# Hybrid decoder layer on eight cores: near bias rows of 3 KB, rotated tokens, and an opening that squares in pairs

## The chip, the cores and the metric

One Trainium2 chip, all 8 cores, each running the same program on its own 64 of 512 token rows. There is no exchange between cores: each core repeats the key and value projections for all 512 tokens. The metric is the device time of the slowest core in microseconds (us). TensorE is called PE, VectorE DVE, ScalarE ACT, GpSimd POOL, SyncE SP.

## The reference, cut to what matters

```python
mod = jax.nn.silu(c) @ w_ada[l] + b_ada[l]
sh_m, sc_m, gt_m, sh_f, sc_f, gt_f = jnp.split(mod, ADA_CHUNKS, axis=-1)
h = rmsnorm(x, g_mix[l]) * (1.0 + sc_m[:, None]) + sh_m[:, None]
proj = h @ w_in[l]          # q, k, v of 8 MoBA heads; 8 NSA query heads, 2 kv groups x 3 branches
o_a = moba_attention(qa, ka, heads_a(va), tab_a)
k_cmp = rmsnorm(compress(kv_heads(kc), cmp_pe_k, cmp_w1_k, cmp_w2_k), k_norm_cmp)
o_b = nsa_attention(qb, k_cmp, v_cmp, k_s, ..., gates, tab_b)
x = x + gt_m[:, None] * (concat([o_a, o_b]) @ w_out[l])
h = rmsnorm(x, g_ffn[l]) * (1.0 + sc_f[:, None]) + sh_f[:, None]
x = x + gt_f[:, None] * ((silu(gate) * up) @ w_down[l])
```

The logits of both head groups get a T5 bias that depends on the head and on the distance between query and key alone: 32 buckets, the last one for every distance of 128 or more. Everything is fp32. Sizes: 512 tokens, width 1024, head size 64, FFN width 2816.

## The kernel before, in words

Tokens lie along the free axis: `xs` holds x transposed as 8 blocks (`kk`) of 128 features by 576 columns, 512 tokens and the core's own 64 once more (`XW`). The work goes in stages.

**Opening.** SP issues the four transfers of `xs` (L309), then the first slot of the early modulation matrix (`mainw(0)`, L334), then key/value weights. ACT squares the 8 blocks (L457), DVE adds them in a chain (L650, L653), PE sums over partitions (L965), runs the first modulation product `rows(0)` (L947), ACT and DVE take root and reciprocal, PE spreads the result over the partitions (L973), and ACT copies it to `rsb` (L472). `columns(0)` (L954) turns the modulation to columns, and DVE's `prepare(0)` scales the first block (L673).

**Phase 1** (8 steps of `kk`). Each step makes block `kk` of the normed input as a high and a low part (`hhi`, `hlo`), splits a weight slot into `whi` and `wlo` (`w_high` on ACT, L468; `w_low` on DVE, L683), and PE multiplies in three passes (L987, L1008). Between them DVE adds one slot of the late modulation (`late(kk - 1)`, L698 and L701), into `acc_l`; its slots come from SP (L317).

**Phases 2 and 3** (8 steps each) project the other keys and values (L987), with the queries of the own 64 tokens (L998, fed by `main<-wq_dram`) and the turning of keys (L1048) in phase 2, and the compressed branch (L1130, `hidden`, which needs `qbd` of DVE L789 and `R` of POOL L429) in phase 3. `reduce_late(V_GTM)` stands in step 0 of phase 2; DVE's `mod_late(V_GTM)` (L711) reads it.

**Bias.** PE makes a table of bias by distance (L958, L959), DVE copies it (L742), ACT writes it to DRAM (L476, 16 rows of 576). Later POOL reads it back as a full tile of biases, each partition's rows shifted by one: `bias_in(q)` (L412), two transfers of 64 partitions for `biasa` after the four moves of `Kst` (L419), two for `biasb` once 8 late sums are done. The attention (L845 on) adds these tiles to the logits.

**Attention, output projection, FFN.** 12 tiles of logits, then the projection, then 24 FFN slots of up and gate (L1253) and 11 of down (L1272), all streamed through rings of buffers (`ringz`, `ringc`, `ringm`, `ringn`, `main`, `ring_a`). Each slot is reloaded when PE has used it.

Each engine runs its own list in the written order and waits on semaphores. SP's list is the main load queue, and in it `late(h)` for `h >= 8` waits for late sums, so a late sum that comes late holds back every load behind it:

```python
def late(h):
    if h >= 8:
        sp.wait_ge(s_lc, h - 7 if h < 12 else h - 3)
    sp.dma_start(late_slot(h), ada_l[h]).then_inc(late_sem(h)[0], 16)
...
for j in range(4):
    mainw(I_C + j)
    late(12 + j)
    keyval(2 * KD + j)
```

Of the kernel before, what the change touches and what calls it, by code (L numbers as in the profile page):

```python
# [26 lines left out]
P = 128  # L27
# [12 lines left out]
NCMP = (SEQ - CL) // CS + 1  # L40
NC = 32
XW = SEQ + TOK
BVW = SEQ + TOK
# [15 lines left out]
N_COLS = C_VALID + 1  # L59
# [12 lines left out]
def layer(nc, xT, xo, cols, shc, oneh, rel, off, gain, ada_e, ada_l, wkv1, wkv2, wq, w1, wo, gu0, gu1, dn,  # L72
          wgl, w2, out):
    bvd = nc.dram_tensor("bias_by_distance", (16, BVW), F32, kind="Internal").ap()

    with ExitStack() as top:
# [21 lines left out]
        xst = sb("xst", [P, 2, 5])  # L98
# [8 lines left out]
        rsb = sb("rsb", [P, XW])  # L107
# [9 lines left out]
        with ExitStack() as c:  # L117
            buf4 = sb("buf4", [P, 4, XW], F32, c)
# [10 lines left out]
        top.enter_context(nc.sbuf_tensor("rest_of_buf4", [P, 4 * XW - 4 * HALF], F32))  # L129
# [45 lines left out]
        onehS = KTa[0:33, 0:2, :].rearrange("p j n -> p (j n)")  # L175
        bvs = KTa[0:16, 2:4, :].rearrange("p j n -> p (j n)")
# [41 lines left out]
        s_R, s_Rz, s_gelu, s_hT, s_hTe, s_kc, s_kce, s_kcs, s_kcst, s_kcn = map(  # L218
            sem, "R_built R_zero gelu_done hidT_psum hidT_evac kc_psum kc_evac kc_ss kc_std kc_normed".split())
# [87 lines left out]
        def _(sp):  # L307
            for i in range(4):
                sp.dma_start(xs[:, 2 * i:2 * i + 2, :], xT[i]).then_inc(s_x[i], 16)  # L309
                if i == 0:  # L310
                    sp.dma_start(par[:, :], cols).then_inc(s_par, 16)

# [26 lines left out]
            mainw(0)  # L339
# [63 lines left out]
        def _(pool):  # L403
# [30 lines left out]

# [8 lines left out]
        def _(act):  # L443
# [7 lines left out]
            for kk in range(KD):  # L451
                if kk % 2 == 0:
# [928 lines left out]
```

## Time and profile before

| quantity | value |
|---|---|
| median of 3 runs | 282.78 us (282.4 to 283.3) |
| the profiled execution, its own time | 282.29 us |
| its span, slowest core (core 4) | 280.5 us (cores 275.1 to 280.5) |
| busy PE / DVE / ACT / POOL | 228.2 / 123.5 / 79.6 / 18.6 us |
| moved by DMA | 86.27 MB, mean 308 GB/s |
| DMA queue of SP / POOL / ACT, share of 16 engines' span | 80.5% / 13.7% / 1.0% |

A view of windows gives, for each stretch of the span, the busy time of each engine, the clock granted to PE as a share of 2.4 GHz, the mean busy share of the 16 DMA engines, and the rate in GB/s. The chain of waits follows back what ended last. In the timeline the bracket holds an engine's idle time before the row and what ended it.

### The profile page before, as it was taken

To read this page: it belongs to the slowest core of one execution; us is meant where nothing else is said; L and a number is where in the kernel's file an instruction comes from. 1 tells how busy PE (TensorE), PEld (TensorE's weight loads), DVE (VectorE), ACT (ScalarE), POOL (GpSimd) and SP (SyncE) were. 2 spreads that over 40 slices of the span, in tenths; PEclk is the share of its full clock that TensorE was granted. 3 is DMA by queue.
4 is the path that set the end of the run, shared out by engine and by line. 5 is a ranking of instruction groups with operands and counts; after the bars stand their busy time and mean duration, and the time that the engine had idled before them with its cause. 6 is when DMAs were issued, how large, how long until landed. Compare 5 with 4: busy or idle time off the path is not lost.

```text
span 280.5 us, 3135 instructions; the slowest of 8 cores (275.1 to 280.5 us)
## 1 busy us (share of the span) xinstructions
PE 228.2 (81%) x1192; PEld 128.7 (46%) x1192; DVE 123.5 (44%) x228; ACT 79.6 (28%) x156; POOL 18.6 (7%) x31
## 2 busy tenths in 40 slices
PE   2077999999999399699999995993999998557752
PEld 0055677668655168466785652441333333112110
DVE  0544477776561834858566979706500000100002
ACT  4623132322820042336228545342100000000000
POOL 4000000000508000000004020000000000000000
PEclk9998699999999989999999999997799999999998
DMA  7999999999999999999999999999999999999951
GB/s 186 302 332 335 310 336 320 330 307 323 331 259 270 326 306 344 324 300 273 279 304 348 317 331 348 336 334 335 341 326 330 327 328 334 337 338 345 336 175 39
DMA packets 18799, 86.27 MB, mean 308 GB/s; under 512 B 2347, under 2 KB 2987, under 8 KB 12896
## 3 DMA queue, kind: packets, MB, share of 16 engines
q1 hardware_dynamic: 16024, 73.15, 80.5%
q0 software_dynamic: 2064, 12.06, 13.7%
q10 hardware_dynamic: 696, 0.87, 1.0%
q8 instruction: 9, 0.15, 0.2%
q14 instruction: 6, 0.05, 0.1%
HBM read 85.25 MB, written 0.30 MB: 305 GB/s over the span
## 4 chain that ended last, share of the span: by engine, by line
DMA 49%; PE 32%; DVE 10%; issue 3%; ACT 3%; SPq 1%; DVEq 0%
DMA main<-dn_dram 12%; DMA ringc<-gu_dram 10%; DMA wraw<-wkv_dram 10%; PE ps L987 9%; DMA VA<-ada_l_dram 7%; DMA KTb<-wkv_dram 6%; PE ps L1253 4%; DMA xs<-xT_dram 4%; PE ps L1130 3%; PE ps L1183 3%; DVE acc_l L701 2%; PE ps L1008 2%; PE ps L947 1%; PE ps L1059 1%; PE ps L1086 1%
## 5 line engine op out<-in xcount | busy, mean ns | idle before, releaser
L987 PE MATMUL ps<-whi,hhi 128*128 128x512 f32 x96 | 40.6, 423 | 0.1
L987 PE MATMUL ps<-whi,hlo 128*128 128x512 f32 x96 | 38.1, 397 | 0.0
L987 PE MATMUL ps<-wlo,hhi 128*128 128x512 f32 x96 | 38.1, 397 | 0.0
L701 DVE SCALAR_TENSOR_TENSOR acc_l<-ring_a,silc,acc_l 128x1024 f32<-128x1024 f32 x24 | 30.7, 1281 | 4.8 <-DMA ring_a<-ada_l_dram 4.2
L683 DVE TENSOR_TENSOR wlo<-wraw,whi 128x512 fp32r<-128x512 f32 (+1 forms) x20 | 15.9, 796 | 22.2 <-ACT whi L468 22.1
L468 ACT ACTIVATE whi<-wraw 128x512 fp32r<-128x512 f32 (+1 forms) x20 | 14.3, 717 | 36.0 <-PE ps L987 19.4
L987 PEld LDWEIGHTS ps<-whi,hhi 128*128 128x128 f32 x96 | 18.4, 192 | 10.9 <-issue 6.9
L987 PEld LDWEIGHTS ps<-whi,hlo 128*128 128x128 f32 x96 | 18.3, 191 | 4.2
L987 PEld LDWEIGHTS ps<-wlo,hhi 128*128 128x128 f32 x96 | 18.5, 193 | 3.3
L925 DVE TENSOR_TENSOR actn<-ps,sil 128x512 f32<-128x512 f32 (+1 forms) x3 | 1.9, 647 | 39.7 <-ACT sil L630 39.7
L1253 PE MATMUL ps<-ringz,xof 128*64 128x512 f32 (+1 forms) x64 | 14.5, 600 | 1.1 <-ACT xof L623 0.7
L932 DVE TENSOR_TENSOR h<-ps,mod 128x256 f32<-128x256 f32 x2 | 0.8, 421 | 32.6 <-PE ps L1272 32.6
L998 PE MATMUL ps<-main,ho 128*64 128x512 f32 x32 | 8.8, 677 | 5.0 <-DMA main<-wq_dram 4.3
L1272 PE MATMUL ps<-main,actT 128*64 128x512 f32 x32 | 7.7, 605 | 5.1 <-DMA main<-dn_dram 5.1
L582 ACT ACTIVATE PT<-ps 128x512 f32<-128x512 f32 x12 | 7.1, 598 | 15.0 <-PE ps L1068 15.0
L1068 PE MATMUL ps<-shp,L 128*128 128x128 f32 x48 | 7.4, 281 | 4.4 <-DVE L L861 3.4
L630 ACT ACTIVATE sil<-ps 128x512 f32<-128x512 f32 (+1 forms) x3 | 1.7, 563 | 31.8 <-PE ps L1253 31.8
L1068 PEld LDWEIGHTS ps<-shp,L 128*128 128x128 f32 x48 | 5.3, 140 | 11.6 <-DVE L L861 7.2
L947 PE MATMUL ps<-main,silc 128*32 128x256 f32 x128 | 9.7, 424 | 0.5 <-DVE sh L665 0.5
L1130 PE MATMUL ps<-main,R 128*64 128x256 f32 x64 | 7.8, 385 | 2.2 <-DVE qbd L789 2.2
L482 ACT ACTIVATE hhi<-buf,sh 128x512 fp32r<-128x512 f32 x8 | 5.8, 725 | 13.2 <-DVE buf L673 13.2
L1272 PE MATMUL ps<-ringm,actT 128*64 128x512 f32 x24 | 5.8, 605 | 4.6 <-DMA ringm<-dn_dram 4.6
(187 smaller groups left out, 345.8 us busy)
## 6 DMA issues: line engine op xcount, KB each, us to landing
ring_a<-ada_l_dram SPq DMA_DIRECT2D x28, 512.0 KB, 15.2
main<-ada_e_dram SPq DMA_DIRECT2D x8, 1024.0 KB, 17.7
main<-wq_dram SPq DMA_DIRECT2D x4, 1024.0 KB, 24.7
main<-w_dram SPq DMA_DIRECT2D x4, 1024.0 KB, 24.3
main<-wo_dram SPq DMA_DIRECT2D x4, 1024.0 KB, 10.8
ringz<-gu_dram POOLq DMA_DIRECT2D x4, 1024.0 KB, 17.6
main<-gu_dram SPq DMA_DIRECT2D x4, 1024.0 KB, 25.7
main<-dn_dram SPq DMA_DIRECT2D x4, 1024.0 KB, 33.4
```

The lines of the kernel that those rows point to most:

```text
L468: nc.scalar.activation(split(0, w), raw_slot(w), ACT.Copy).then_inc(s_whi, 1)
L582: nc.scalar.activation(PT[:, t % 8, :], T_BANK[t % 2][:, :], ACT.Copy).then_inc(s_PTe, 1)
L683: TT(split(1, w), raw_slot(w), split(0, w).bitcast(F32), ALU.subtract).then_inc(s_wlo, 1)
L701: ins = STT(acc_l[:, :], w_, s_, acc_l[:, :], ALU.mult, ALU.add)
L947: mm = MM(MISC[q:q + 32, 256:512], view(silc[:, k:k + 1], [[0, 32]]), main[:, main_slot(e), 256 * k:256 * k + 256], start=(k < 4), stop=(k ...
L987: mm = MM(bank[:, :], H[h][:, kk, P * t:P * t + P], split(p, w)[:, c0:c0 + 512], start=(kk == 0 and i == 0), stop=(kk == KD - 1 and i == 2))
L998: mm = MM(Q_BANK[64 * a:64 * a + 64, :], ho[:, kk, :], main[:, main_slot(I_Q + j), c:c + HALF], start=(kk == 0), stop=(kk == KD - 1))
L1068: mm = nc.tensor.transpose(T_BANK[t % 2][:, P * j:P * j + P], L[:, t % 4, P * j:P * j + P], ident)
L1130: mm = MM(MISC[64 * kv:64 * kv + 64, 0:256], R[:, kv, c, :, :].rearrange("p g n -> p (g n)"), main[:, main_slot(I_C + j), 512 * c4 + 256 * ...
L1183: mm = MM(O_BANK[64 * a:64 * a + 64, :], mixT[:, kk, :], main[:, main_slot(j), c:c + HALF], start=(kk == 0), stop=(kk == KD - 1))
L1253: mm = MM(ps[1 + 2 * (s % 2) + b][64 * a:64 * a + 64, 0:w], h2T[:, kk, :], f_slot(f)[:, c:c + w], start=(kk == 0), stop=(kk == KD - 1))
L1272: mm = MM(ps[0][64 * a:64 * a + 64, :], actT[:, i, :], f_slot(f)[:, c:c + HALF], start=(i == 0), stop=(i == N_HID - 1))
```

## The change

1. **Bias.** The table by distance shrinks from 576 to 256 distances (`BVW`). PE makes it with distances on the partitions (two small products, one DVE copy of 32 columns), and ACT writes it to DRAM in two transfers whose rows are runs of 4 elements (16 bytes), 512 runs each. POOL reads back only the 192 nearest distances (`near_in`, 64 rows of 3 KB a transfer, four transfers). ACT fills the bias tiles from them and from one constant a head (`bias_fill(q)`, 7 instructions, twice): 320 far keys a head, and the near 192. `near_in(1)` waits for `bias_fill(0)`.
2. **Rotated tokens.** The tokens are rotated on the host so that each core's own 64 stand last. The second copy of them goes: `xs` and all that is made of it has 512 columns, not 576. A mask for each block of 64 (`C_BLK`) hides the later ones. `R` has 32 windows with no zeroed column, `kcE` and `Kst` carry 8 columns more, and each move of `Kst` has rows of 2112 bytes where it had two of 1 KB.
3. **Opening.** `mainw(0)` is issued after the second of the four transfers of `xs`. ACT squares the even blocks, DVE the odd ones and adds each pair, PE sums over partitions pair by pair (16 small products, not 5), `rows(0)` stands between pairs 1 and 2 on PE, and a DVE reduction adds the four results. `columns(0)` comes before the spreading. The first block is scaled straight from PSUM; ACT's copy to `rsb` follows the first `hhi`.
4. **Late sums.** In phase 1 `late(kk - 1)` becomes `late(kk - 2)`, with `late(6)` behind `w_low(KD)`. `reduce_late(V_GTM)` moves from step 0 to step 1 of phase 2.

```diff
-BVW = SEQ + TOK
+OWN = slice(SEQ - TOK, SEQ)
+NEAR = MAX_DIST + TOK
+BVW = NEAR + TOK
+KW = SEQ // 2 + CL // 2 - CS // 2
...
-    bvd = nc.dram_tensor("bias_by_distance", (16, BVW), F32, kind="Internal").ap()
+    bvd = nc.dram_tensor("bias_by_distance", (2, 2, BVW, 4), F32, kind="Internal").ap()
...
-            mainw(0)
+            for i in range(4):
+                sp.dma_start(xs[:, 2 * i:2 * i + 2, :], xT[i]).then_inc(s_x[i], 16)
+                if i == 0:
+                    sp.dma_start(par[:, :], cols).then_inc(s_par, 16)
+                if i == 1:
+                    mainw(0)
...
-                    pool.dma_start((biasa, biasb)[q][64 * a:64 * a + 64, :, :],
-                                   bass.AP(bvd.tensor, (8 * q + a) * BVW, [[1, TOK], [2 * BVW, 4], [1, SEQ]])
-                                   ).then_inc(s_bias[q], 16)
+                    pool.dma_start(near[64 * a:64 * a + 64, :, :],
+                                   bass.AP(bvd.tensor, (2 * a + q) * 4 * BVW, [[4, TOK], [1, 4 * NEAR]])
+                                   ).then_inc(s_nin, 16)
...
-            pool.wait_ge(s_lc, 8)
-            bias_in(1)
+            pool.wait_ge(s_bias, 1)
+            near_in(1)
...
-            act.dma_start(bvd, bvs[:, 0:BVW]).then_inc(s_bvd, 16)
+            for i in range(2):
+                act.dma_start(bvd[:, :, P * i:P * i + P, :].rearrange("a q e j -> e (a q) j"),
+                              bvs[:, 16 * i:16 * i + 16].rearrange("p (h j) -> p h j", j=4)).then_inc(s_bvd, 16)
...
+            def bias_fill(q):
+                b_ = (biasa, biasb)[q]
+                hide = lambda k: par[:, C_BLK + k:C_BLK + k + 1]
+                for j in range(4):
+                    nc.scalar.activation(b_[:, j, NEAR:SEQ].rearrange("p (b n) -> p b n", n=TOK),
+                                         view(hide(3), [[1, 5], [0, TOK]]), ACT.Identity,
+                                         bias=par[:, C_FAR + 4 * q + j:C_FAR + 4 * q + j + 1])
+                act.wait_ge(s_nin, 32 * (q + 1))
+                for k in range(3):
+                    i = nc.scalar.activation(b_[:, :, TOK * k:TOK * k + TOK],
+                                             view(near[:, TOK * k, 0:1], [[1, 4], [4, TOK]]), ACT.Identity,
+                                             bias=hide(k))
+                i.then_inc(s_bias, 1)
...
             kT_out(1)
             w_high(KD + 7)
+            bias_fill(0)
...
             w_high(2 * KD + 3)
+            act.wait_ge(s_lc, 8)
+            bias_fill(1)
...
+            def squares(i):
+                dve.wait_ge(s_x[i], 16)
+                b_ = 2 * (i % 2)
+                TT(buf4[:, b_ + 1, :], xs[:, 2 * i + 1, :], xs[:, 2 * i + 1, :], ALU.mult).then_inc(s_sqo, 1)
+                dve.wait_ge(s_sq, i + 1)
+                dve.wait_ge(s_sqo, i + 1)
+                TT(VA[:, i, :], buf4[:, b_, :], buf4[:, b_ + 1, :], ALU.add).then_inc(s_sqd, 1)
...
+            for i in range(4):
+                pe.wait_ge(s_sqd, i + 1)
+                for t in range(4):
+                    mm = MM(ps[2][:, 4 * i + t:4 * i + t + 1], VA[:, i, P * t:P * t + P], ones[:, 0:1], start=True, stop=True)
+                if i == 1:
+                    pe.wait_ge(s_silc, 1)
+                    rows(0)
...
-                late(kk - 1)
+                if kk >= 2:
+                    late(kk - 2)
             w_low(KD)
+            late(6)
...
                 if kk == 0:
                     gates()
+                elif kk == 1:
                     reduce_late(V_GTM, ADA)
```

PE's list at its start (`KTa`, `KTb` hold the distance table's operands, `xst` the norms, `mixT` the modulation rows), before:

```order
L965 MATMUL ps<-ones,rsb 128x1 x4
L965 MATMUL ps<-ones,rsb 64x1
L947 MATMUL ps<-main,silc 32x256 x8
L973 MATMUL ps<-shp,xst 128x128 x4
L973 MATMUL ps<-shp,xst 128x64
L954 MATMUL ps<-shp,mixT 128x1 x2
L947 MATMUL ps<-main,silc 32x256 x8
```

and now:

```order
L1010 MATMUL ps<-ones,VA 128x1 x8
L990 MATMUL ps<-main,silc 32x256 x8
L1010 MATMUL ps<-ones,VA 128x1 x8
L997 MATMUL ps<-shp,mixT 128x1 x2
L1019 MATMUL ps<-shp,xst 128x128 x4
L990 MATMUL ps<-main,silc 32x256 x8
```

The first modulation product stands between the sums, and the turning to columns ahead of the spreading.

ACT's list in phase 2, from the eighth weight split on (`qn` and `qsq` lie in `VA`), before:

```order
L520 ACTIVATE KTa<-ps 128x512
L468 ACTIVATE whi<-wraw 128x512
L537 ACTIVATE small<-small,eps 128x8
L520 ACTIVATE KTa<-ps 128x512
L468 ACTIVATE whi<-KTb 128x512
```

and now:

```order
L529 ACTIVATE KTa<-ps 128x512
L473 ACTIVATE whi<-wraw 128x512
L537 ACTIVATE biasa<-par 128x320 x4
L542 ACTIVATE biasa<-near,par 128x4x64 x3
L563 ACTIVATE small<-small,eps 128x8
L529 ACTIVATE KTa<-ps 128x512
L473 ACTIVATE whi<-KTb 128x512
```

Seven instructions stand ahead of the root of the query norms and of the third turned key block.

## Rows read from the trace of the kernel before

**Rows 1.** The page: DMA packets in all, and three queues (SP, POOL, ACT)
```profile
DMA packets 18799, 86.27 MB, mean 308 GB/s; under 512 B 2347, under 2 KB 2987, under 8 KB 12896
...
q1 hardware_dynamic: 16024, 73.15, 80.5%
q0 software_dynamic: 2064, 12.06, 13.7%
q10 hardware_dynamic: 696, 0.87, 1.0%
```
**Rows 2.** Windows of core 4 by stage: stretch, busy times, PE clock, DMA share, GB/s
```profile
5.00:25.00 20.00, 10.33 (x60) 6.38 (x60) 9.02 (x22) 9.35 (x18) 0.00 (x0) 1.00 0.99 311
25.00:35.00 10.00, 9.12 (x39) 6.51 (x40) 4.14 (x9) 1.89 (x4) 0.00 (x0) 0.66 0.96 318
35.00:72.00 37.00, 37.00 (x229) 27.46 (x228) 27.81 (x44) 12.94 (x23) 0.15 (x1) 1.00 1.00 324
72.00:103.00 31.00, 26.03 (x134) 15.32 (x133) 13.97 (x20) 9.10 (x19) 10.06 (x13) 0.94 1.03 290
103.00:120.00 17.00, 14.71 (x76) 11.32 (x76) 11.74 (x19) 6.18 (x17) 0.00 (x0) 1.00 0.98 341
120.00:140.00 20.00, 20.00 (x116) 13.50 (x113) 12.41 (x18) 7.64 (x15) 0.00 (x0) 1.00 0.94 282
195.00:265.00 70.00, 57.93 (x269) 18.90 (x269) 7.58 (x8) 5.26 (x8) 0.00 (x0) 0.97 1.00 335
```
**Rows 3.** DMA issues of core 4: count, KB each, us to landing
```profile
biasa<-bias_by_distance POOLq DMA_DIRECT2D x2, 512.0 KB, 15.0
...
Kst<-kcE POOLq DMA_DIRECT2D x4, 128.0 KB, 8.0
...
bias_by_distance<-KTa ACTq DMA_DIRECT2D x1, 36.0 KB, 6.0
```
**Rows 4.** Timeline of PE: one query product in full, its fourth, and the first `hidden`
```profile
82.71 1.94 PE L998 MATMUL ps<-main,ho 128*64 128x512 f32 x8
...
96.79 3.03 PE L998 MATMUL ps<-main,ho 128*64 128x512 f32 x8 [4.30 <-DMA main<-wq_dram]
...
119.22 1.95 PE L1130 MATMUL ps<-main,R 128*64 128x256 f32 x16 [2.20 <-DVE qbd L789]
```
**Rows 5.** Chain of waits, 0 to 30 us: start, us, what
```profile
13.38 0.69 ACT buf L457
...
15.86 2.14 PE ps L965 x10
...
19.86 2.62 PE ps L973 x10
...
23.38 0.82 DVE buf L673
...
25.88 1.62 PE ps L1008 x3
```
**Rows 6.** Timeline of ACT: its DMA issue in the opening, and phase 2
```profile
22.53 0.32 ACTq L476 DMA_DIRECT2D bias_by_distance<-KTa  x1
...
107.38 0.60 ACT L520 ACTIVATE KTa<-ps 128x512 f32<-128x512 f32 x1 [1.90 <-PE ps L1048]
...
110.58 0.60 ACT L520 ACTIVATE KTa<-ps 128x512 f32<-128x512 f32 x1 [2.04 <-PE ps L1048]
```
**Rows 7.** Timeline of DVE and SP's queue, 80 to 116 us
```profile
80.42 0.68 DVE L711 COPY mod<-ps 128x512 f32<-128x512 f32 x1
...
90.25 0.69 DVE L683 TENSOR_TENSOR wlo<-wraw,whi 128x512 fp32r<-128x512 f32 x1 [7.96 <-ACT whi L468]
...
94.26 2.67 DVE L701 SCALAR_TENSOR_TENSOR acc_l<-ring_a,silc,acc_l 128x1024 f32<-128x1024 f32 x2
...
113.14 1.28 DVE L701 SCALAR_TENSOR_TENSOR acc_l<-ring_a,silc,acc_l 128x1024 f32<-128x1024 f32 x1 [2.67 <-DMA ring_a<-ada_l_dram]
...
95.56 0.33 SPq L317 DMA_DIRECT2D ring_a<-ada_l_dram  x1
```

More of the change, by code:

```diff
@@ L159, in layer @@
         with ExitStack() as c:
-            xs = sb("xs", [P, KD, XW], F32, c)
+            xs = sb("xs", [P, KD, SEQ], F32, c)
         with ExitStack() as c:
-            kcE = sb("kcE", [P, 2, 2, 256], F32, c)
-            Kst = sb("Kst", [P, 2, 2, 256], F32, c)
+            kcE = sb("kcE", [P, 2, 2, KW], F32, c)
+            Kst = sb("Kst", [P, 2, 2, KW], F32, c)
             R = sb("R", [P, 2, CL // 2, 2, NC], F32, c)
+            with ExitStack() as n:
+                near = sb("near", [P, NEAR, 4], F32, n)
             hidn = sb("hidn", [P, 256], F32, c)
@@ L307, in _ @@
         def _(sp):
[L308 to L311, printed above, removed]
             def late(h):
@@ L481, in _ @@
                 s_ = sh[:, kk:kk + 1]
-                nc.scalar.activation(hhi[:, kk, :], tb(kk)[:, 0:SEQ], ACT.Identity, bias=s_).then_inc(s_hhi, 1)
-                nc.scalar.activation(ho[:, kk, :], tb(kk)[:, SEQ:XW], ACT.Identity, bias=s_)
+                nc.scalar.activation(hhi[:, kk, :], tb(kk), ACT.Identity, bias=s_).then_inc(s_hhi, 1)
+                if kk == 0:
+                    nc.scalar.activation(rsb[:, :], ps[3][:, :], ACT.Copy).then_inc(s_rsb, 1)
+                nc.scalar.activation(ho[:, kk, :], tb(kk)[:, OWN], ACT.Identity, bias=s_)
                 w_high(kk + 1)
@@ L736, in _ @@
             dve.wait_ge(s_pre, 1)
-            dve.wait_ge(s_xstd, 1)
-            nc.vector.reciprocal(xst[:, 1, 0:4], xst[:, 0, 0:4])
-            nc.vector.reciprocal(xst[0:TOK, 1, 4:5], xst[0:TOK, 0, 4:5]).then_inc(s_xrec, 1)
-            rows_out(0)
-            dve.wait_ge(s_bvp, 1)
-            nc.vector.tensor_copy(bvs[:, 0:512], ps[0][0:16, :])
-            nc.vector.tensor_copy(bvs[:, 512:BVW], ps[1][0:16, 0:BVW - 512]).then_inc(s_bvs, 1)
+            for i in range(4):
+                squares(i)
+                if i == 1:
+                    dve.wait_ge(s_bvp, 1)
+                    nc.vector.tensor_copy(bvs, ps[0][:, 0:32]).then_inc(s_bvs, 1)
+                if i == 2:
+                    rows_out(0)
+            dve.wait_ge(s_ssp, 1)
+            nc.vector.tensor_reduce(xst[:, 0, :], view(ps[2][:, 0:1], [[1, 4], [4, 4]]), AXX, ALU.add).then_inc(s_xsum, 1)
+            dve.wait_ge(s_xstd, 1)
+            nc.vector.reciprocal(xst[:, 1, :], xst[:, 0, :]).then_inc(s_xrec, 1)
+            columns_out(0)
             prepare(0)
@@ L1301, in shape_constants @@
     oneh[NB_] = np.where(d < 0, NEG, 0.0)
-    return shc, oneh, valid
+    return oneh
 def kernel(**inputs):
```

144 lines of the change are left out of this document (67 added, 77 removed).

## The prediction

> **What bounds the kernel now.** I read the page's DMA part first. Its queues add up to 95% of the 16 engines' span and 86.27 MB [rows 1]. The windows by stage show that this is no average over full and empty stretches: from 5 to 120 us and from 195 to 265 us the DMA share is 0.96 to 1.03 throughout, while PE is idle in places [rows 2]. So the time is that of the bytes, at 324 to 341 GB/s where nothing special happens, some 3.0 us a MB. Two stretches differ. From 72 to 103 us the engines are as full (1.03) but move only 290 GB/s: here the `Kst` moves and the bias tiles pass [rows 2, 3]. From 120 to 140 us the share is 0.94 and PE is busy all 20 us: here PE sets the pace, and a gain in bytes counts only as far as PE comes to this stretch earlier. PE's own waits before it are two: 4.30 us for the fourth query slot, a DMA, whose product then takes 3.03 us where another took 1.94 (the granted clock of the stretch is 0.94 where it is 1.00 around it), and 2.20 us for `qbd` [rows 4].
>
> **Bytes.** A bias transfer falls from 512 to 192 KB; four of them save 1.31 MB. The four of `xs` fall from 576 to 512 KB, 0.26 MB; the smaller table, the wider `cols` and `Kst` and the smaller write to DRAM come to 0.04 MB less. At 3.04 us a MB (329 GB/s, the mean of 35 to 72 and 103 to 120 us by time) the last two are **-0.9 us**.
>
> The bias bytes have a price of their own. Lower bound: the same 3.04 us a MB, 4.0 us. Upper bound: the 31 us of the slow stretch at 329 GB/s would have moved 1.2 MB more, 3.7 us, and put down to the 2.62 MB of bias and `Kst` alone this makes 4.4 us a MB, 5.8 us. I take the middle, **-5.0 us**, since part of the lost rate is `Kst`'s, which stays, and part comes back right after (341 GB/s).
>
> **The small writes.** The table now goes to DRAM in 1024 runs of 16 bytes, 64 on each of 16 engines. No row shows such a run. Lower bound: their bytes alone, nothing. Upper: the mean packet of ACT's queue, 1.0% of 16 x 280.5 us over 696, is 64 ns at 1.25 KB, so 4.1 us. SP's mean packet is 225 ns at 4.6 KB; a line through the two falls to some 4 ns at no bytes, 0.3 us in all [rows 1]. I take **+1.0 us**, nearer to the line, for it has two points. The Trainium skill (DMA: Bandwidth & Descriptors, Specifications) says that below 512 bytes the engines read, modify and write, which speaks against this edit; by it the line's end would be too low.
>
> **The opening.** The last `xs` lands later: 2.10 MB and the 1.05 MB of `mainw(0)` stand in its way where 2.36 MB did, 2.5 us at 311 GB/s [rows 2]. Squares begin at 13.38 + 2.5 = 15.9 instead of 13.38 [rows 5]. Behind that the list is shorter: one square (0.6) and one add (0.7) to 17.2, four of the five L965 products (1.7) to 18.9, reduction, root and reciprocal (about 0.8, an estimate: three small instructions and their handovers) to 19.7, four fifths of L973 (2.1) to 21.8, and L673 without the 64 extra columns and without ACT's copy ahead (0.8) to 22.6, against 24.2. `rows(0)` has left the path (it filled the 1.86 us between L965's end at 18.00 and L973 [rows 5]); its slot lands ahead of the last two `xs`. First product of phase 1 at 24.3 instead of 25.88: 1.6 us, if ACT is there. ACT has to issue two transfers of 512 runs first; one of 16 rows took 0.32 us [rows 6], and at most four times that each, a longer list, makes 2.6 us, which would hold `hhi` to about 24.2. So the opening brings PE 0 to 1.6 us, and I count 0.8. In time it is worth less, since DMA is full: only the idle 4% of the ten us from 25 to 35 can be filled [rows 2], **-0.4 us**.
>
> **Work that others hide.** `bias_fill` adds 14 ACT instructions. ACT moves a column in about 1.1 ns (0.60 us for 512 [rows 6]), so 4 x 320 and 3 x 256 columns are 2.3 us a time, up to 3.3 with each one's own start. The first stands ahead of the query norm's root and of the key block at 107.38; it begins when the weight split before them ends, at about 105.2, so the block is out at 108.4 to 109.4, and PE turns the next one only 0.6 us before ACT takes it at 110.58 [rows 6]. Cost nothing, with 0.6 us or more to spare; without that cover 1 us. The second stands between weight splits of phase 3, where ACT is busy 7.64 of 20 us [rows 2]. Reading the near rows is no wait: they are issued where `biasa` was, in step 0 of phase 2, and ACT wants them after step 5. The late sums one step later cost nothing: SP first waits for one (the first) behind `late(5)`, three steps on. `reduce_late` one step later makes DVE's L711 wait, at 80.42 [rows 7], for a PE product at about 85.5; DVE is idle there for 7.96 us, until 90.25 [rows 7], so this is hidden as long as weights land no earlier than 87.5.
>
> **Sum.** -0.9 - 5.0 + 1.0 - 0.4 = -5.3 us. PE has room for it: what it can win before 120 us is 4.30 + 1.1 + 2.2 + 0.8 = 8.4 us, of which the fourth query slot gives 4.7 (0.9 of `xs`, 2.5 for the 0.66 MB of `biasa` at 3.8 us a MB, 2.3 for the part of `biasb` in flight before 96.8 us, less the 1.0) and the clock 1.1. The profiled execution took 282.29 us; it would take 277.0. The median of the runs is 0.5 above it, so I forecast **277.5 us** against 282.78.
>
> **Rivals.**
> *Bias rows cost double.* Each bias transfer goes to 64 partitions. If such a one moves at half of 324 GB/s while it holds the engines, the 1.31 MB are 8.1 us and not 5.0: 274.4 us. For it: the slow stretch lies where they pass. Against it: its whole deficit is 3.7 us, and the packets of POOL's queue took only 3.2 us a MB. The Trainium skill (SBUF — State Buffer, Door 1: The DMA port swizzle) says that partitions 0 to 63 reach only 8 of the 16 ports, as few as 0 to 31. By that rule this rival holds; a stretch at 290 and not near 160 GB/s agrees only in part, since other transfers share it. Chance 0.12.
>
> *DVE's order holds SP back.* SP stands before `late(13)` (95.56) until the late sum at 94.26 is done [rows 7]. L711 now waits to 85.6, with its late sum it ends at 87.5, then the splits and the key norm come first (94.26 - 90.25 = 4.0 us), so the sum comes at 91.5, 2.8 us earlier and not 5. If the loads behind it then take as long to land, the `ring_a` slot at 113.14 and `qbd` behind it move by 2.8, and PE waits more than 2.2 us at `hidden`. 280.0 us. Against it: less of `biasb` stands before these loads. Chance 0.17.
>
> *Slower: the 16-byte runs.* If a run takes an engine as long as an average packet of SP's queue, 225 ns, 64 of them stop all queues for 14.4 us at about 22 us, where DMA is full: 282.8 - 6.3 + 14.4 = 290.9 us. It decides from 6.3 / 64 = 98 ns a run. For it: 36 KB in 16 rows took 6.0 us to land [rows 3]. Against it: ACT's own packets took 64 ns. Chance 0.06.
>
> *The bytes were not what set the end.* If PE's two waits are kept by something else (`qbd` by DVE's list, the fourth slot by SP's), the stretch from 120 us begins when it did, and the freed DMA time becomes idle: 282.8. The 4.30 us wait ends with a landing while all engines are full, so little speaks for it. Chance 0.05, runs of about 98 ns included.
>
> **Numbers.** Forecast 0.60, double price 0.12, DVE's order 0.17, slower 0.06, no effect 0.05. A measurement can tell 0.3%, 0.85 us. Faster 0.88 (the first three, less 0.01 for their tails), within 0.06, slower 0.06. The range goes from the double price, 274.4, over the DVE case to the forecast with the small writes at their upper end (277.5 + 3.1 = 280.6), and leaves out the last two cases and some of the tails.
>
> **What would show it.** DMA total near 84.7 MB, share near 1.0 before 120 us; the stretch of the near rows over 305 GB/s; the wait at the fourth query slot under 1 us and its product at 2 us; the last pair's square at about 15.9 and the first product of phase 1 at 24.3; ACT's queue with over 1700 packets at a small share of the engines. Wrong: ACT's queue over 2.5% of the engines; PE idle over 4 us before `hidden`; or DMA share under 0.9 from 72 to 120 us, which would say that something else has become the bound.

## The result, and the profile after the change

The changed kernel takes **286.26 us** (median of 10 runs) against 282.51 us of the kernel before, run beside it: ratio 1.0136, 95% interval 1.011 to 1.0161. Forecast was 277.5 with a range of 274.4 to 280.6. The profiled execution took 285.62 us, its slowest core's span is 283.7. Ratios here and below are to the kernel before on the same chip, over the undisturbed runs of both; 0.1% is 0.28 us.

The page's DMA lines, to be held against [rows 1]:

```profile
DMA packets 19439, 84.66 MB, mean 298 GB/s; under 512 B 3387, under 2 KB 4060, under 8 KB 13536
...
q1 hardware_dynamic: 16024, 72.90, 81.6%
q0 software_dynamic: 1680, 10.77, 11.3%
q10 hardware_dynamic: 1720, 0.81, 1.2%
```

The bytes went as forecast (84.66 MB, 1.61 less). ACT's queue has its 1024 new packets and takes 1.2% of the engines, 0.2 points more than before. By this line the small writes cost 0.6 us. (A packet is one contiguous piece that a DMA engine moves. A run, below, is a contiguous piece of a transfer in memory.) The windows by stage (columns as in [rows 2]) say otherwise:

```profile
5.00:25.00 20.00, 15.52 (x83) 12.41 (x84) 9.40 (x23) 7.20 (x13) 0.00 (x0) 1.00 0.97 303
25.00:35.00 10.00, 8.94 (x60) 6.40 (x62) 5.58 (x11) 2.77 (x5) 0.00 (x0) 1.00 0.99 191
35.00:72.00 37.00, 30.00 (x185) 21.66 (x178) 20.47 (x34) 8.51 (x14) 0.00 (x0) 0.95 0.99 278
72.00:103.00 31.00, 26.46 (x134) 16.32 (x133) 16.84 (x23) 9.61 (x22) 8.55 (x10) 0.94 1.02 324
103.00:120.00 17.00, 17.00 (x85) 12.84 (x84) 10.74 (x14) 11.17 (x25) 1.06 (x2) 1.00 1.00 321
120.00:140.00 20.00, 18.39 (x109) 12.17 (x109) 14.24 (x25) 10.36 (x20) 0.00 (x0) 1.00 0.86 278
195.00:265.00 70.00, 59.15 (x279) 20.12 (x274) 10.73 (x17) 6.42 (x13) 0.00 (x0) 0.95 0.99 335
```

The stretch of the near rows rose from 290 to 324 GB/s, as forecast. But from 25 to 35 us only 191 GB/s move where 318 did [rows 2], and the share is still 0.99. A finer cut, first of the kernel after (core 4), then of the one before (core 4):

```profile
20.00:30.00 10.00, 9.31 (x62) 6.17 (x62) 5.63 (x10) 3.24 (x7) 0.00 (x0) 1.00 1.00 224
30.00:40.00 10.00, 8.94 (x55) 6.79 (x54) 5.05 (x10) 2.65 (x4) 0.00 (x0) 1.00 1.01 235
40.00:50.00 10.00, 7.39 (x39) 5.30 (x38) 5.09 (x9) 2.38 (x4) 0.00 (x0) 0.83 0.95 223
50.00:60.00 10.00, 6.34 (x41) 4.20 (x39) 5.30 (x9) 2.09 (x5) 0.00 (x0) 1.00 0.99 296
```

```profile
20.00:30.00 10.00, 8.21 (x42) 6.56 (x43) 5.83 (x13) 3.05 (x7) 0.00 (x0) 0.79 0.98 326
30.00:40.00 10.00, 10.00 (x64) 6.55 (x63) 5.72 (x11) 2.13 (x5) 0.00 (x0) 0.87 0.99 327
40.00:50.00 10.00, 10.00 (x62) 7.37 (x64) 7.51 (x13) 3.63 (x6) 0.00 (x0) 1.00 0.99 328
50.00:60.00 10.00, 10.00 (x71) 7.31 (x64) 6.66 (x12) 2.66 (x4) 0.00 (x0) 1.00 1.00 320
```

In 40 us the kernel after moves 9.8 MB and the one before 13.0: 3.2 MB less, **9.8 us** at 329 GB/s. All eight cores move 227 to 239 GB/s from 20 to 50 us. The DMA issues (count, KB each, median us to landing) show what is late:

```profile
main<-ada_e_dram SPq DMA_DIRECT2D x8, 1024.0 KB, 27.4
...
w2S<-w_dram ACTq DMA_DIRECT2D x1, 128.0 KB, 33.7
wglS<-wgl_dram ACTq DMA_DIRECT2D x1, 96.0 KB, 32.7
...
bias_by_distance<-KTa ACTq DMA_DIRECT2D x2, 8.0 KB, 22.8
```

The table's two writes of 8 KB take 22.8 us to land (the later one 27.9), where one of 36 KB took 6.0 [rows 3]. The early modulation slots beside them land after 27.4 us where the kernel before has 17.7, and the two loads behind them on ACT's queue after some 33. So the slow stretch begins a few us after the two writes are issued (19.08 and 19.52 us, below) and lasts about as long as they do. The late landing on ACT's own queue is no proof by itself: the same `wglS` load lands after 24.5 us in e3 and 23.3 in e6, below, which cost nothing that can be measured. Timelines of the opening (start, us, engine, line, operation):

```profile
14.89 0.63 ACT L463 ACTIVATE buf<-xs 128x512 f32<-128x512 f32 x1 [0.58 <-DMA xs<-xT_dram]
...
19.08 0.41 ACTq L478 DMA_DIRECT2D bias_by_distance<-KTa  x1
...
19.52 1.03 ACTq L478 DMA_DIRECT2D bias_by_distance<-KTa  x1
...
24.26 0.47 PE L1052 MATMUL ps<-hhi,whi 128*128 128x512 f32 x1 [0.69 <-DVE hlo L712]
```

The opening itself did what was forecast: the first product of phase 1 starts at 24.26 (24.3 forecast, 25.88 before), with the granted clock of 25 to 35 us at 1.00 where it was 0.66 [rows 2]. PE then waits for the slots of the early modulation (waits of the whole span: us in total, times, longest):

```profile
PE ps L990 <- DMA main<-ada_e_dram: 8.1, 5, 2.6
```

The first `hidden` product comes at 123.19 us, 4.0 later than in [rows 4]; the end is 3.2 us later.

### The profile page after: what moved, and what is told of

The parts are those of the page before. It is cut to its first block, busy times and chain, and to the rows that moved or that the text cites. A ratio compares the mean times of both kernels' runs of the same rounds, so it can differ in the third digit from the quotient of the medians.

```text
span 283.7 us, 3185 instructions; the slowest of 8 cores (278.6 to 283.7 us)
## 1 busy us (share of the span) xinstructions
PE 232.5 (82%) x1212; PEld 134.6 (47%) x1212; DVE 123.7 (44%) x228; ACT 83.4 (29%) x166; POOL 17.9 (6%) x30
## 2 busy tenths in 40 slices
DMA packets 19439, 84.66 MB, mean 298 GB/s; under 512 B 3387, under 2 KB 4060, under 8 KB 13536
## 3 DMA queue, kind: packets, MB, share of 16 engines
q1 hardware_dynamic: 16024, 72.90, 81.6%
## 4 chain that ended last, share of the span: by engine, by line
PE 45%; DMA 39%; DVE 7%; ACT 3%; issue 2%; SPq 2%; DVEq 0%; ACTq 0%
PE ps L1297 13%; PE ps L1031 12%; DMA main<-dn_dram 11%; DMA main<-ada_e_dram 10%; DMA KTb<-wkv_dram 8%; DMA ring_a<-ada_l_dram 6%; DMA xs<-xT_dram 4%; PE ps L1042 3%; PE ps L1174 3%; PE ps L1227 3%; DVE acc_l L737 2%; PE ps L1141 1%; PE ps L1130 1%; PE ps L1316 1%; PE ps L1010 1%
## 5 line engine op out<-in xcount | busy, mean ns | idle before, releaser
L719 DVE TENSOR_TENSOR wlo<-wraw,whi 128x512 fp32r<-128x512 f32 (+1 forms) x20 | 15.9, 795 | 12.4 <-ACT whi L473 12.4
L990 PE MATMUL ps<-main,silc 128*32 128x256 f32 x128 | 10.3, 447 | 8.1 <-DMA main<-ada_e_dram 8.1
L990 PEld LDWEIGHTS ps<-main,silc 128*32 128x32 f32 x128 | 3.7, 121 | 12.8 <-DMA main<-ada_e_dram 10.2
L1297 PEld LDWEIGHTS ps<-ringz,xof 128*64 128x64 f32 x64 | 4.9, 153 | 9.3 <-issue 8.2
## 6 DMA issues: line engine op xcount, KB each, us to landing
main<-ada_e_dram SPq DMA_DIRECT2D x8, 1024.0 KB, 27.4
```

Of the source, the lines that this page charges most:

```text
L719: TT(split(1, w), raw_slot(w), split(0, w).bitcast(F32), ALU.subtract).then_inc(s_wlo, 1)
L990: mm = MM(MISC[q:q + 32, 256:512], view(silc[:, k:k + 1], [[0, 32]]), main[:, main_slot(e), 256 * k:256 * k + 256], start=(k < 4), stop=(k ...
L1297: mm = MM(ps[1 + 2 * (s % 2) + b][64 * a:64 * a + 64, 0:w], h2T[:, kk, :], f_slot(f)[:, c:c + w], start=(kk == 0), stop=(kk == KD - 1))
```

## The experiments

Two theories stood first. **A**: the write of the table in 1024 runs of 16 bytes takes the time, the rest is as forecast. **B**: the new opening order does (`mainw(0)` ahead of the last `xs`). The kernel e1, which is the changed one with the table written in four rows of 4 KB, is what most others build on.

**e1, four rows.** PE forms the table with the heads on four partitions (four products), DVE copies it into place.

```diff
-            for i in range(2):
-                act.dma_start(bvd[:, :, P * i:P * i + P, :].rearrange("a q e j -> e (a q) j"), ...).then_inc(s_bvd, 16)
+            act.dma_start(bvd.rearrange("a q e j -> (a q) (e j)"), bvs).then_inc(s_bvd, 16)
```

> The changed kernel, but the table of biases goes to DRAM as 4 rows of 4 KB in one transfer (PE makes it with heads on the partitions in four products, DVE copies it interleaved in two), instead of 1024 runs of 16 bytes. The bytes, the 3 KB near rows, the rotated tokens, the opening and the late sums stay as changed. Theory A (the 16-byte runs slow every queue from 20 to 50 us: 329 - 231 GB/s over 30 us is 2.9 MB or 9 us, 140 ns a run): 276 to 278 us, ratio 0.98, and 320 GB/s or more from 20 to 50 us. Rival B (the low rate there comes from the new order of loads or from where the tensors lie in DRAM): 285 to 287 us, 225 to 240 GB/s from 20 to 50 us. Rival C (the late sums and the order of DVE hold SP back): about 284 us with a full rate from 20 to 50 us.

277.09 us, ratio 0.9838 (0.9803 to 0.9873). Windows (core 2):

```profile
20.00:30.00 10.00, 9.31 (x61) 6.24 (x61) 5.91 (x12) 3.63 (x7) 0.00 (x0) 1.00 1.01 316
30.00:40.00 10.00, 10.00 (x66) 7.36 (x68) 6.61 (x12) 3.61 (x6) 0.00 (x0) 1.00 0.98 329
40.00:50.00 10.00, 10.00 (x71) 7.31 (x63) 6.79 (x13) 2.65 (x4) 0.00 (x0) 1.00 0.99 329
50.00:60.00 10.00, 10.00 (x69) 6.95 (x68) 7.60 (x12) 2.98 (x6) 0.00 (x0) 1.00 0.99 336
```

The slow stretch is gone (13.1 MB in the 40 us, where the changed kernel moved 9.8) and with it 9.2 us by the medians (286.26 to 277.09), 8.4 by the ratios. Everything else in the change is still there, so A holds.

**e2, the kernel before plus the runs.** The same 1024 runs, to a DRAM tensor that nobody reads.

```diff
+            for i in range(2):
+                act.dma_start(dum[:, P * i:P * i + P, :].rearrange("h e j -> e h j"),
+                              xs[:, 0, 16 * i:16 * i + 16].rearrange("p (h j) -> p h j", j=4)).then_inc(s_dum, 16)
```

> The kernel before, with 1024 extra runs of 16 bytes to a DRAM tensor that nothing reads, in two transfers on ACT's queue behind the table's write. Theory A: 290 to 292 us (282.5 + 9), 225 to 250 GB/s for some 30 us after 23 us. Rival B: 282 to 284 us and the rate as before.

290.07 us, ratio 1.0295 (1.0249 to 1.034). Windows (core 2):

```profile
30.00:40.00 10.00, 10.00 (x50) 7.39 (x50) 6.04 (x11) 2.44 (x5) 0.00 (x0) 1.00 0.94 210
40.00:50.00 10.00, 10.00 (x71) 7.22 (x71) 5.57 (x10) 2.98 (x6) 0.00 (x0) 1.00 0.98 233
```

The runs alone, in the other kernel, cost 2.95%, 8.3 us. Taken away and added, they give the same effect.

**e3 to e6: what about the runs costs.** Each is e1 with one more piece of ACT's queue, whose data nobody uses.

```diff
+    dum = nc.dram_tensor("small_runs", (4, 256, 16), F32, kind="Internal").ap()
...
+            for i in range(2):
+                act.dma_start(dum[:, P * i:P * i + P, 0:4].rearrange("h e j -> e h j"),
+                              xs[:, 0, 16 * i:16 * i + 16].rearrange("p (h j) -> p h j", j=4)).then_inc(s_bvd, 16)
```

This is e5: 1024 runs of 16 bytes to DRAM, each at the head of 64 bytes of its own. In e3 the target is the SBUF tile `cm[:, :, 4 * i:4 * i + 4]` instead (1024 runs of 16 bytes into SBUF). In e6 it is `dum[:, P * i:P * i + P, :]` (1024 runs of 64 bytes). In e4 it is `dum[P * i:P * i + P, :]` of a (256, 16) tensor (256 runs of 64 bytes). In all four ACT and POOL also wait for the extra pieces before phase 2 begins, at about 70 us; the pieces have landed long before.

> The four-row kernel with 1024 extra runs of 16 bytes from SBUF to SBUF at the same place. If the count of runs is what costs, whatever they write to (A1): 285 to 287 us, like the changed kernel. If it is the small write to DRAM that costs (A2): within 1.5 us of the four-row kernel. Rival B says nothing here: no difference.

> The four-row kernel with 256 extra runs of 64 bytes to DRAM, the same 16 KB as the 1024 runs. If each run costs about 140 ns (A): a quarter of 9 us, so 2.2 us over the four-row kernel. If the bytes written in pieces below some size cost by the byte: 9 us over it. Rival B: no difference.

> The four-row kernel (277.1 us) with 1024 extra runs of 16 bytes to DRAM, each alone in its own 64 bytes there, so that no two engines write into the same 64 bytes. If a run of 16 bytes to DRAM is slow by itself (A3): 284 to 287 us and a rate of 225 to 250 GB/s for some 25 us. If it is slow because up to four runs of other engines meet in the same 64 bytes (A4): 276 to 278 us.

> The four-row kernel with 1024 extra runs of 64 bytes to DRAM, side by side, 64 KB in all. If the size of a run decides (small below 64 bytes, free from 64 on): 276 to 278 us. If the count of runs to DRAM decides, and 256 were too few to show: 284 to 287 us.

e3: ratio 0.9802 (0.9743 to 0.9861). e4: 0.9796 (0.9737 to 0.9855). e5: 0.9928 (0.9895 to 0.996). e6: 0.9851 (0.9803 to 0.99). The yardstick is the mean of e1 and its repeat e17, 0.9826. Against it runs into SBUF cost nothing that can be measured (-0.7 us, 1.8 either way, from two runs), nor do 1024 runs to DRAM if each is 64 bytes (e6: 0.7 us, 1.5 either way): it is not their number alone. e4, which expected 2.2 us if the number decides and 9 if the bytes do, shows neither. Runs of 16 bytes with 64 bytes to themselves cost 1.0% of 282.5, 2.9 us (1.1 either way), which is between e5's two expectations. Windows of e5 (core 2):

```profile
20.00:30.00 10.00, 8.20 (x37) 5.88 (x37) 5.11 (x9) 3.13 (x6) 0.00 (x0) 1.00 1.02 280
30.00:40.00 10.00, 10.00 (x64) 6.49 (x63) 4.40 (x9) 1.81 (x3) 0.00 (x0) 1.00 0.98 289
40.00:50.00 10.00, 10.00 (x72) 7.19 (x70) 7.17 (x13) 3.62 (x6) 0.00 (x0) 1.00 0.98 285
```

The changed kernel's runs, four to each 64 bytes, cost 3.1%, 8.8 us by ratios (0.9 either way). Spread over the 64 runs of each engine this is an estimate of about 45 and 137 ns a run. The size at which a run stops costing lies somewhere from 16 to 64 bytes; nothing between was tried.

**e7, the bias bytes put back.** e1 with the far part of the rows read from the table as well, 1.31 MB, and then overwritten by `bias_fill`.

```diff
+                    pool.dma_start((biasa, biasb)[q][64 * a:64 * a + 64, :, NEAR:SEQ],
+                                   bass.AP(bvd.tensor, (2 * a + q) * 4 * BVW, [[4, TOK], [64, 4], [1, SEQ - NEAR]])
+                                   ).then_inc(s_nin, 16)
...
+            pool.wait_ge(s_lc, 8)
...
+                act.wait_ge(s_nin, 64 * (q + 1))
...
-                act.wait_ge(s_nin, 32 * (q + 1))
```

The fill now waits for its reads before its far part as well, and POOL waits for 8 late sums before the second pair; e9 and e14 to e16 have this too. In the traces neither wait holds anything up: the last bias read of e7 is issued at 115.75 us and such a read lands in some 19 us, but ACT reaches the fill only at 143.71; in e9 these are 107.47, some 13 and 126.82.

> The four-row kernel, with the 320 KB that each near transfer leaves out read as well: four more transfers of POOL into the far part of the bias tiles, which the fill then overwrites. 1.31 MB more in the same stretch, 512 KB runs as before (rows of 1280 bytes). My term was 5.0 us (4.0 to 5.8): 281 to 283 us. If the bytes are not what the change wins by: under 278.5. If bias transfers cost double: over 285 us.

299.72 us, ratio 1.0637 (1.0607 to 1.0666): 22.6 us over e1 and not 5. Windows (core 6):

```profile
80.00:90.00 10.00, 6.69 (x29) 3.44 (x27) 3.01 (x4) 0.32 (x1) 6.19 (x4) 1.00 1.04 119
90.00:100.00 10.00, 4.58 (x10) 1.59 (x11) 2.02 (x4) 1.26 (x2) 0.00 (x0) 0.54 0.97 214
...
120.00:130.00 10.00, 7.80 (x49) 5.00 (x47) 3.18 (x8) 1.49 (x5) 0.00 (x0) 1.00 1.06 129
130.00:140.00 10.00, 1.05 (x3) 0.87 (x4) 1.80 (x4) 0.63 (x1) 0.00 (x0) 0.59 0.94 179
```

Again the share is full and the rate falls by half and more, now in reads. 299.72 is over the 285 named for the double price, but that price is 8.1 us, so none of the three explains it; e9 to e11 and e14 to e16 follow it up.

**e8, the order of the opening undone.** e1 with `mainw(0)` behind all `xs`, `rows(0)` behind the sums and `columns(0)` behind the spreading.

```diff
-                if i == 1:
-                    mainw(0)
+            mainw(0)
...
-                if i == 1:
-                    pe.wait_ge(s_silc, 1)
-                    rows(0)
```

> The four-row kernel with the first modulation slot loaded after all four transfers of xs, its product after all sums, and its columns after the spreading, as before; squares by pairs and all else stay. My term for the whole opening was 0.4 us: 277.1 to 277.9 us. If the opening is what brings PE forward and this reaches the end: 278.7 us, 1.6 more. PE's first product of phase 1 later than in the four-row kernel by 0 to 2 us.

277.08 us, ratio 0.9831 (0.9802 to 0.986), as e1. Theory B falls, and the opening's order is worth nothing that can be measured (1.0 us either way). It does not move PE either: the first product of phase 1 starts at 24.52 us, in e1 at 24.64. The squares in pairs and the first block straight from PSUM stay in e8, so the 1.6 us that PE gained come from these, and e8 does not price them.

**e9, e10, e11: the same reads from places apart.** In each a bias read takes its rows from a large weight tensor, every row from its own place; e10 is the kernel before, e9 is e7, e11 is e1 with its near rows.

```diff
-                                   bass.AP(bvd.tensor, (2 * a + q) * 4 * BVW, [[4, TOK], [64, 4], [1, SEQ - NEAR]])
+                                   bass.AP(dn.tensor, (2 * a + q) * P * SLOT_W, [[SLOT_W, TOK], [SEQ, 4], [1, SEQ - NEAR]])
```

That is e9. In e10 the new source is `bass.AP(dn.tensor, (2 * a + q) * P * SLOT_W, [[SEQ, TOK], [TOK * SEQ, 4], [1, SEQ]])`, in e11 `[[SLOT_W, TOK], [1, 4 * NEAR]]` at the same offset.

> The kernel is the one with the table in four rows (e1, 277.1 us, ratio 0.9838) plus 1.31 MB: four transfers to 64 partitions of rows of 1280 bytes, as in e7 (299.7 us, ratio 1.064), but each row now comes from its own place in a large weight tensor, where in e7 the rows of all partitions overlapped in one 4 KB table. The far part of the bias tiles gets weights instead of bias before it is overwritten, or not, so the output is not the reference's. Theory H, what costs is that many rows are read from the same few KB: the bytes at 3.04 us a MB and no more, +4 to +5 us over e1, 281 to 282 us, ratio 0.998 to 1.001, landing of these transfers near 10 us. Theory S, what costs is the shape (1280-byte rows into 64 partitions, Rival a of the prediction): as e7, 298 to 300 us. Between the two, at 8 us over e1 (285), the double price of 64 partitions.

> The kernel before, its four bias transfers (512 KB each, rows of 2 KB) now read from separate places of a large weight tensor and no more from the table, whose rows overlap for neighbouring partitions; bytes, rows and targets are the same, the bias values are wrong. Theory H (overlapping reads cost): the stretch from 72 to 103 us rises from 290 to some 320 GB/s and the time falls by up to 3.7 us, to 279 or 280, ratio 0.987 to 0.993. Theory K (the lost rate there is the Kst moves', or four rows of 2.3 KB are spread enough): no change, ratio 0.997 to 1.003.

> The kernel of e1 with its four near transfers (192 KB each, 3 KB rows overlapping in one 4 KB table) reading from separate places of a large weight tensor; the near part of the bias is wrong. Theory H: the near rows pay a surcharge too. In e7 1.31 MB cost 22.6 us where their bytes are 4 us, 14 us a MB too much; with the same surcharge 0.79 MB would be 11 us, but rows four times as long meet in the same 4 KB less often, so I expect 1 to 4 us gained, 273 to 276 us, ratio 0.970 to 0.980, and 103 to 120 us over 315 GB/s (293 in e1). Theory N: 3 KB rows cost their bytes alone: 277 us, ratio 0.982 to 0.987.

e9: 283.31 us, ratio 1.0041 (1.0014 to 1.0068). e10: 0.9993 (0.9964 to 1.0021). e11: 0.9791 (0.9742 to 0.984). From places apart the same 1.31 MB cost 2.15% or 6.1 us over e1 and e17 (1.0 either way, from the two intervals), not 22.6. That is somewhat over the upper bound of 5.8 and under the 8.1 of the double price. The kernel before paid no surcharge for its overlapping reads (0.2 us, 0.8 either way). Whether the near rows pay one stays open: e11 is 1.0 us under e1 and e17, 1.5 either way, which is in the range expected with a surcharge, and its rate from 103 to 120 us is 317 GB/s where e1 has 293.

**e12, the late sums undone.** e1 with `late(kk - 1)` and `reduce_late` in step 0.

```diff
-                if kk >= 2:
-                    late(kk - 2)
+                late(kk - 1)
```

> The kernel of e1 with the late sums where the kernel before had them: one a step earlier, and their reduction on PE in step 0 of phase 2. The prediction costs this at nothing: 277.1 us, ratio 0.981 to 0.987. The rival (DVE's order holds SP back, 2.8 us) says that undoing it is worth up to 2.8 us: 274.3 us, ratio 0.974.

276.26 us, ratio 0.9817 (0.978 to 0.9855), as e1. PE does notice the move. Timelines of PE, first of e1, then of e12 (the first query product and the first `hidden`):

```profile
75.45 3.41 PE L1044 MATMUL ps<-main,ho 128*64 128x512 f32 x8 [2.78 <-ACT VA L496]
```

```profile
74.23 1.94 PE L1042 MATMUL ps<-main,ho 128*64 128x512 f32 x8 [1.06 <-ACT VA L496]
...
110.27 1.95 PE L1173 MATMUL ps<-main,R 128*64 128x256 f32 x16 [1.68 <-issue]
```

In e1 PE waits 1.7 us longer before the first query product, and its first `hidden` comes at 113.05, 2.8 us later. The end does not tell the two apart (1.2 us either way): while DMA sets the pace, the 2.8 us are not seen in the time.

**e13 and e18: one partition for each 64 bytes.** This is e5 with another target and source: the four runs that share 64 bytes now come from one partition, so that no two partitions write the same 64 bytes. They lie side by side in DRAM and 32 bytes apart in SBUF, and the trace still shows 1024 packets of 16 bytes. Whether one engine moves all four is not shown.

```diff
-                act.dma_start(dum[:, P * i:P * i + P, 0:4].rearrange("h e j -> e h j"),
-                              xs[:, 0, 16 * i:16 * i + 16].rearrange("p (h j) -> p h j", j=4)).then_inc(s_bvd, 16)
+                act.dma_start(dum[i], view(xs[:, 0, 32 * i:32 * i + 1], [[8, 4], [1, 4]])).then_inc(s_bvd, 16)
```

> The kernel of e1 (277.1 us, ratio 0.9838) plus 1024 runs of 16 bytes to an unused DRAM tensor, in the place of e5's, but the four runs that share 64 bytes now come from one and the same partition, one behind the other, where in the changed kernel they come from four transfers' rows of neighbouring partitions... the targets are dense, 64 bytes a partition. Theory E, sharing costs because several engines write the same 64 bytes at once: as e5 or less, +0 to +2.5 us, 277 to 280 us, ratio 0.980 to 0.993. Theory L, every run costs a read and a write of its 64 bytes, and neighbours in line wait for one another whoever sends them: as in the changed kernel, +7 to +9 us, 284 to 286 us, ratio 1.008 to 1.016.

> The kernel of e1 once more, as the neighbour of the other two: ratio to the kernel before 0.980 to 0.988 if the ratio does not depend on the chip; 0.99 or more if this chip moves it, which would take some 0.8% off e13, e14 and e15.

> The kernel of e13 once more: over e17 by 2.0 to 3.3% (5.6 to 9 us) if runs that share 64 bytes cost that whoever writes them (theory L), by under 1.2% if one engine for a line makes them as cheap as runs apart (theory E).

e13: ratio 1.0129 (1.0089 to 1.0169), on a chip where the kernel before took 278.2 us. Since that left a doubt, e17 (e1's kernel) and e18 (e13's) ran side by side on another: 0.9814 (0.9788 to 0.9839) and 1.0193 (1.0171 to 1.0216), 276.97 and 287.37 us. The difference is **10.4 us** by the medians, more than the 5.6 to 9 expected for theory L. Windows of e18 (core 5):

```profile
20.00:30.00 10.00, 7.09 (x38) 5.50 (x39) 3.34 (x8) 3.20 (x6) 0.00 (x0) 0.91 1.00 276
30.00:40.00 10.00, 10.00 (x48) 7.11 (x48) 4.72 (x10) 2.45 (x5) 0.00 (x0) 0.75 1.00 208
40.00:50.00 10.00, 10.00 (x71) 7.02 (x69) 6.92 (x13) 2.75 (x6) 0.00 (x0) 1.00 1.00 216
50.00:60.00 10.00, 8.05 (x42) 5.86 (x41) 4.89 (x10) 2.03 (x4) 0.00 (x0) 0.83 0.95 274
```

These four add up to 9.7 MB. Theory E falls in the form that was tried: runs that share 64 bytes are no cheaper from one partition than from four neighbours.

**e14, e15, e16: why e7 was so dear.** e9 with the far rows overlapping in the weight tensor as they did in the table (e14), the same with a partition's four rows 8 KB apart (e15), and e14 with the near rows from the same 4 KB (e16).

```diff
-                                   bass.AP(dn.tensor, (2 * a + q) * P * SLOT_W, [[SLOT_W, TOK], [SEQ, 4], [1, SEQ - NEAR]])
+                                   bass.AP(dn.tensor, (2 * a + q) * P * SLOT_W, [[4, TOK], [64, 4], [1, SEQ - NEAR]])
```

That is e14 against e9. In e15 the second pair is `[SLOT_W, 4]`; in e16 the near rows come from `dn.tensor` at the same offset too, with `[[4, TOK], [1, 4 * NEAR]]`.

> As e9 (283.3 us, ratio 1.004), but the far rows of each transfer overlap within 4 KB of the weight tensor, with the offsets that they had in the table in e7 (16 bytes from partition to partition, 256 bytes from row to row). Theory O, the overlap costs: as e7, 297 to 301 us, ratio 1.055 to 1.067. Theory T, it was the table (just written, or the near rows read from it at the same time): as e9, 281 to 284 us, ratio 1.000 to 1.008.

> As e14, but a partition's four rows lie 8 KB apart, so that each 1.5 to 2.3 KB of DRAM serve 64 rows and not 256. If the number of rows that want the same bytes sets the price: between e9 and e14, near 286 to 290 us, ratio 1.014 to 1.03; the kernel before read its bias so (64 rows over 2.3 KB), and spreading these made no difference, so its own price would be that of e9: then 281 to 285 us, ratio 1.000 to 1.01.

> As e14, but the near rows come from the same 4 KB of the weight tensor as the far rows of their transfer, so that near and far overlap just as in e7; only the tensor differs. If near and far together on one place were e7's cost (22.6 us over e1): 297 to 301 us, some 8% over e17. If it was the table's own tensor: as e14, 1.5 to 3% over e17.

e14: 1.0125 (1.0092 to 1.0158), somewhat over the 1.008 named for theory T. e15: 1.012 (1.0091 to 1.0149), between its two. Both ran on e13's chip, where that kernel gave 0.64% less than its repeat e18, so these two may be dearer by as much. e16: 1.0133 (1.0108 to 1.0159), 8.8 us over e17 beside it. All are far from e7's 1.0637, so theory O falls and what e7 paid hangs on the table's own tensor. The overlap has at most a small price: e16's 8.8 us against e9's 6.1, measured on different chips. What about the table made e7 dear stays open. Its place in memory and that it was written in the same execution were not told apart, and the kernel before read 2.1 MB from its table and paid no more than from places apart (e10).

## Why the prediction was wrong

**The failed step is the small writes.** Of the sum -0.9 - 5.0 + 1.0 - 0.4, the third term should have been +8.8 (9.2 by the medians of e1), outside its own bounds of 0 to 4.1. I had drawn a line through the mean packets of two queues, whose packets are mostly long and mostly reads, read it off at 16 bytes, and taken a packet's own time for what it costs all queues. What the runs show instead: 1024 runs of 16 bytes to DRAM cost 2.9 us where each has 64 bytes to itself and 8.8 where four share them, some 45 and 137 ns a run, and hardly any of this is in the runs' own packets. The trace keeps the time of every single packet. In the kernel after, the 1024 packets of 16 bytes start from 22.8 to 45.6 us and took 9 ns each, near what the line said, and the same 9 ns in e3 (into SBUF) and in e5. SP's packets of 8 KB, from 26 to 50 us, took 621 ns on the mean there, 392 in e1, 416 in e6 and 446 in e5. So the line was near the mark for what it measured, and the term was mis-sized because that is not the cost.

The rival "slower: the 16-byte runs" is what happened, in place and sign. It had 98 ns as its turning point and 225 ns as its price; 137 ns is three fifths of that. Its mechanism, that the run itself holds an engine for so long, is right only in part: the time is lost, but on the other queues' packets. I gave it 0.06 because ACT's own packets took 64 ns; such a number could not have shown the cost of these either.

The Trainium skill (DMA: Bandwidth & Descriptors, Specifications) was cited for a read, modify and write below 512 bytes, and the sentence spoke against the edit. The runs agree for 16 bytes (3.1%) and show no cost clear of the noise at 64 bytes (e4, e6). The same page (Why small descriptors are slow (HBM only)) says that transfers within SBUF don't suffer so; e3 agrees, at 0.9802.

**The sign I had named to watch was blind.** "ACT's queue over 2.5% of the engines" never came: it shows 1.2%, with 9 us lost. The share of a queue is the time of its own packets. Here the time appears on the others': SP's mean packet went from 225 to 231 ns (81.6% of 16 x 283.7 us over 16024), 6 us over all engines, for 0.3% fewer bytes. The rate beside a full share told it, the share did not. The other two signs of being wrong stayed away as well (PE idle before `hidden` 1.6 us, DMA share 1.02 and 1.00 from 72 to 120 us), and the signs named for a right forecast came, from the 84.66 MB to the fourth query slot (the square 1.0 us early). None of them looked at the rate from 20 to 60 us, the one place where the time went.

**Bytes.** With the runs gone the change brings 1.74% (mean of e1 and e17), 4.9 us (0.6 either way). That fits the two byte terms at 3.04 us a MB, 0.9 + 4.0: the bias bytes came near their lower bound and not at 5.0. The slow stretch from 72 to 103 us did rise to 324 GB/s after (319 in e1), but part of that was lost again at once: from 103 to 120 us the rate is 321 where it was 341 [rows 2], and 293 in e1. The double price would make 9.0 with the 0.9 and falls by the same 4.9 us. e9's 6.1 us are for rows of 1280 bytes, which were never in either kernel.

**The opening.** Each time came right to 1.0 us (last pair's square at 14.89, not 15.9; first product at 24.26). What its 1.6 us are worth in time was not measured: e8 undoes the order but keeps them, and -0.4 us is under what a ratio can tell here. That PE's start counts for little while DMA sets the end is argued from e12, where 2.8 us of PE's place do not show in the time.

**Hidden work.** `bias_fill` takes 3.9 us and not 2.3 to 3.3: a copy of 320 columns takes 0.55 us, and one of 256 columns from the near rows, every fourth element of which it reads, 0.75. Timeline of ACT, kernel after:

```profile
110.28 1.91 ACT L537 ACTIVATE biasa<-par 128x320 f32<-128x320 f32 x4
112.09 2.02 ACT L542 ACTIVATE biasa<-near,par 128x256 f32<-128x256 f32 x3
114.20 0.58 ACT L529 ACTIVATE KTa<-ps 128x512 f32<-128x512 f32 x1
115.66 0.60 ACT L529 ACTIVATE KTa<-ps 128x512 f32<-128x512 f32 x1 [0.36 <-PE ps L1092]
```

The key block behind it still goes out before ACT runs dry (it waits 0.36 us for PE's next), so the cover held. The late sums cost nothing in time (e12), which speaks against "DVE's order holds SP back" as well: without the move that rival expected 274.3 us (0.974), and the interval of e12 ends at 0.978. The wait of 2.78 us at the first query product is new and was not foreseen. The wait at the fourth query slot is gone, as forecast, even in the slower kernel. Timeline of PE in e1:

```profile
93.38 1.94 PE L1044 MATMUL ps<-main,ho 128*64 128x512 f32 x8
...
113.05 1.95 PE L1176 MATMUL ps<-main,R 128*64 128x256 f32 x16 [1.61 <-issue]
```

Its product is back at 1.94 us, and the first `hidden` comes 6.2 us earlier than in [rows 4]. At the end of the span 4.1 us of these are left (276.4 against 280.5), close to the 4.9 of the bytes.

**The version to keep** is e1: the whole change with the table written in four long rows, 277.0 us, 1.7% under the kernel before and 3% under the changed one.

## What to carry to other kernels

Judge a write to DRAM by its packets, not by its bytes: in these runs a packet was what lies together both in SBUF and in DRAM. In e18 the 64 bytes lie together in DRAM, but the source has them in pieces of 16, and it was as dear as any. Turn the data on the chip first (here four products and two copies) and write long rows. When you cost a transfer that no row shows, a packet's own time is not what it costs the others; keep a wide upper bound, or measure it added to a kernel whose time is known, as e2 does. And when DMA is full, read the rate beside the share: a queue can take 1% of the engines and still slow all the others by nearly a third.

## What was not expected of the hardware

- 1024 writes of 16 bytes, 16 KB in all, slow all queues for some 30 us, from about 329 GB/s to between 208 and 235, at a share near 1.0. As 64-byte writes, four times the bytes, they cost nothing that can be measured (0.7 us, 1.5 either way).
- The 16-byte packets themselves took 9 ns each, dear or not; the time stands on SP's packets of 8 KB, 621 ns where it was 392.
- Four 16-byte writes to the same 64 bytes cost about three times what four apart do (8.8 against 2.9 us), and 10.4 us where one partition writes all four.
- 1.31 MB of short rows read from a 16 KB table cost 22.6 us, the same rows overlapping in a weight tensor 8 to 10 us, and from places apart 6.1. The first of these is unexplained.
